# Spreading the second forget unit's steps, and the last x tile normalised on another engine

## The diff under test

The long steps 3 to 7 of H1 move from (`hq`, 0) steps 2, 4, 6 and H1 steps 3, 7 to (`hq`, 0) steps 2, 5 and H1 steps 0, 4, 7. The first pair's score work moves one step later with them: `scores0` to step 4, `scores1` and `hg_state` to step 6, and the work of ScalarE and VectorE for it likewise. In the front, ScalarE computes the reciprocal deviations of x two tiles ahead instead of one, and tile 7 is normalised by VectorE, behind `make_bounds`, in one operation that subtracts the mean and multiplies; GpSimd does tiles 0 to 6.

```diff
-PART_AT = {(UNIT_NO["hq", 0], 2): 3, (UNIT_NO["hq", 0], 4): 4, (UNIT_NO["hq", 0], 6): 5, (H1, 3): 6, (H1, 7): 7}
+PART_AT = {(UNIT_NO["hq", 0], 2): 3, (UNIT_NO["hq", 0], 5): 4, (H1, 0): 5, (H1, 4): 6, (H1, 7): 7}
...
-        (0, 3, ("scores0",)), (0, 5, ("scores1", "hg_state")), (0, 7, ("hg_o",)), (1, 4, ("mix",))):
+        (0, 4, ("scores0",)), (0, 6, ("scores1", "hg_state")), (0, 7, ("hg_o",)), (1, 4, ("mix",))):
...
         def turn_x(t):
-            pe.wait_ge(x_normed, t + 1)
+            if t < NT - 1:
+                pe.wait_ge(x_normed, t + 1)
+            else:
+                pe.wait_ge(last_x_normed, 1)
...
         x_rstd(0)
+        x_rstd(1)
         for t in range(NT):
-            if t < NT - 1:
-                x_rstd(t + 1)
+            if t < NT - 2:
+                x_rstd(t + 2)
...
                 elif n == 1:
+                    copy_hq(0)
+                elif n == 2:
                     level_exps(0)
-                    copy_hq(0)
-                elif n == 6:
+                elif n == 7:
                     copy_state("hg_state", 0)
...
         make_bounds()
+        dve.wait_ge(x_rstd_ready, NT)
+        ts(x_in[NT - 1][:], x_in[NT - 1][:], stats[:, 2 * NT - 2:2 * NT - 1], stats[:, 2 * NT - 1:2 * NT], ALU.subtract,
+           ALU.mult).then_inc(last_x_normed, 1)
...
-                if n == 0:
+                if n == 1:
                     level_args(0)
-                elif n in (1, 2):
+                if n in (1, 2):
                     copy_keys(0, 2 * n - 2)
                     copy_keys(0, 2 * n - 1)
-                elif n == 3:
+                elif n == 4:
                     select_scores(0, 0)
-                elif n == 5:
+                elif n == 6:
                     select_scores(0, 1)
...
-        for t in range(NT):
+        for t in range(NT - 1):
             x_norm(t)
```

More of the change, by code:

```diff
@@ L532, in hymba_layer @@
         sem("set_up"), sem("x_stats"), sem("x_normed"), sem("x_turned"), sem("x_placed"))
-    x_rstd_ready = sem("x_rstd_ready")
+    x_rstd_ready, last_x_normed = sem("x_rstd_ready"), sem("last_x_normed")
     smalls_turned, smalls_placed = sem("smalls_turned"), sem("smalls_placed")
```

## The program it belongs to

```python
mod = silu(c) @ w_ada + b_ada
shift, scale, gate = jnp.split(mod, 3, axis=-1)
h = layernorm(x) * (1.0 + scale) + shift
rq, rk, rv, rg, hq, hf, hi, hg = jnp.split(h @ w_in, SPLIT_POINTS, axis=-1)
ret = rmsnorm(retention(rotary(rq), rotary(rk), rv)) * silu(rg)        # 4 heads
hgo = rmsnorm(hgrn2(hq, hf, hi, lb)) * hg_norm_w * silu(hg)            # 8 heads
y = concat([ret, hgo]) @ w_out
out = layernorm(ALPHA * x + gate * y) * ln_w + ln_b
```

## Baseline

| | |
|---|---|
| time, median of 3 executions | 868.7 us (865.99 to 884.07) |
| profiled execution | 866.21 us, slowest core's span 864.4 us |
| spans of the cores | 854.8 to 864.4 us |
| TensorE matmul (PE) busy | 804.3 us, 93% |
| VectorE (DVE) busy | 552.4 us, 64% |
| ScalarE (ACT) busy | 393.9 us, 46% |
| GpSimd (POOL) busy | 200.3 us, 23% |
| granted TensorE clock, core 2 (the slowest) | 0.953 |

### Its profile

How to read it: one execution, slowest core, us unless ns; L and a number is a source line. 1 busy time by engine, 2 the same in 40 slices (tenths; PEclk the granted TensorE clock), 3 DMA queues, 4 the chain that set the end, 5 groups by cost and what they waited for, 6 DMA issues and landing times. The chain is left out here.

```text
span 864.4 us, 12813 instructions; the slowest of 8 cores (854.8 to 864.4 us)
## 1 busy us (share of the span) xinstructions
PE 804.3 (93%) x5009; PEld 725.8 (84%) x5009; DVE 552.4 (64%) x825; ACT 393.9 (46%) x664; POOL 200.3 (23%) x207
## 2 busy tenths in 40 slices
PE   2659999996899999999999999999999999999993
PEld 2648899985799988999888999999998888887882
DVE  4969999566547644237532284455738668774888
ACT  3744544664265312363214633225346556653771
POOL 3510421013202400006000052364110623220340
PEclk9978888988989999999999999999999999999887
DMA  9999999266556535454435444465476465543992
GB/s 274 340 321 333 342 321 302 70 151 175 137 137 154 121 99 135 118 138 112 110 84 137 110 121 112 110 159 126 109 195 185 142 177 169 173 129 89 275 319 97
DMA packets 75372, 149.22 MB, mean 173 GB/s; under 512 B 7448, under 2 KB 24176, under 8 KB 69808
## 3 DMA queue, kind: packets, MB, share of 16 engines
q1 hardware_dynamic: 74368, 146.99, 60.8%
q0 software_dynamic: 224, 1.31, 0.4%
q10 hardware_dynamic: 720, 0.10, 0.1%
HBM read 147.33 MB, written 1.05 MB: 172 GB/s over the span
## 5 line engine op out<-in xcount | busy, mean ns | idle before, releaser
L1663 DVE TENSOR_TENSOR w_low<-w_raw,w_high 128x512 fp32r<-128x512 f32 x229 | 177.2, 807 | 172.0 <-ACT w_high L1217 171.3
L1217 ACT ACTIVATE w_high<-w_raw 128x512 fp32r<-128x512 f32 x242 | 147.1, 627 | 244.4 <-DMA w_raw<-w_pack 243.0
L774 PE MATMUL main<-w_high,h_hi 128*128 128x256 f32 x640 | 183.3, 286 | 0.1
L774 PE MATMUL main<-w_high,h_lo 128*128 128x256 f32 x640 | 181.8, 284 | 0.0
L774 PE MATMUL main<-w_low,h_hi 128*128 128x256 f32 x640 | 181.8, 284 | 0.0
L774 PEld LDWEIGHTS main<-w_high,h_hi 128*128 128x128 f32 x640 | 123.6, 193 | 0.5
L774 PEld LDWEIGHTS main<-w_low,h_hi 128*128 128x128 f32 x640 | 123.7, 193 | 0.3
L774 PEld LDWEIGHTS main<-w_high,h_lo 128*128 128x128 f32 x640 | 123.6, 193 | 0.0
L774 PE MATMUL main<-h_hi,w_high 128*128 128x512 f32 x232 | 95.5, 411 | 7.4 <-DVE h_lo L1672 7.4
L774 PE MATMUL main<-h_lo,w_high 128*128 128x512 f32 x232 | 94.2, 406 | 0.0
L774 PE MATMUL main<-h_hi,w_low 128*128 128x512 f32 x232 | 94.1, 406 | 0.0
(11 more groups left out here) (361 smaller groups left out, 1683.1 us busy)
## 6 DMA issues: line engine op xcount, KB each, us to landing
w_raw<-w_pack SPq DMA_DIRECT2D x224, 256.0 KB, 4.5
ada_in<-w_mod SPq DMA_DIRECT2D x20, 1024.0 KB, 12.8
w_raw<-w_gate SPq DMA_DIRECT2D x64, 256.0 KB, 4.7
x_in<-w_mod SPq DMA_DIRECT2D x12, 1024.0 KB, 11.6
ew_raw<-w_out SPq DMA_DIRECT2D x33, 256.0 KB, 9.3
x_in<-x SPq DMA_DIRECT2D x8, 1024.0 KB, 17.7
x_raw<-x SPq DMA_DIRECT2D x16, 448.0 KB, 5.4
w_raw<-w_out SPq DMA_DIRECT2D x18, 256.0 KB, 10.2
```

The lines of the kernel that those rows point to most:

```text
L774: return nc.tensor.matmul(*a, skip_group_check=True, **k)
L1217: fn(high_of(step), raw_of(step), ACT.Copy).then_inc(w_hi_ready, 1)
L1663: tt(low_of(step), raw_of(step), high_of(step).bitcast(F32), ALU.subtract).then_inc(w_lo_ready["dve"], 1)
```

## Measured

The kernel needs nearly the same time, 0.29% more.

The changed kernel takes 868.19 us, the kernel before 866.12 us (medians of 19 executions each). The ratio is 1.0029, with a 95% interval of 1.0020 to 1.0038: slower by about 2.5 us, well inside the bound of 2% and still clear of the noise. The prediction was 862.7 us, a gain of 6 counted from 868.7 us, the median of the first three executions of the kernel before. Of three of the kernels in the experiments nearly all executions (15 of 16) had pairs of cores at a granted clock of 0.95 or less beside others at 0.97 to 0.99, so these give no time, and their stage is read on the other cores.

What follows compares the result with a forecast made beforehand. TensorE was taken as the bound, busy for 93% of the span. Gains of 1.5 us (front) and 5.5 us (second forget unit) made 7, less 1 for clock: 868.7 - 6 gives 862.7 us, range 856 to 869 us.

Steps and rivals of the forecast that it cites:

- The front: Last x tile normalised by VectorE instead of GpSimd: transposes and first matmul 4 to 5 us earlier, 1.5 us kept.
- the whole 4.75 us: TensorE's idle time before the transposes that follow the last x tile, of which about 1.5 us was counted as gain.
- slack of about 1.5 us: End of the front: last low half of h ready at 157.05 us, taken up by TensorE at 158.70 us.
- The DMA share of 1.02: Between 140 and 150 us, at 302 GB/s: DMA engines full, so the last modulation columns do not land earlier.
- The second forget unit: Long step at the unit's head and even spacing remove most of 9.4 us of TensorE waits; 5.5 us gained.
- 9.4 us in three waits: TensorE's waits in the second forget unit: 4.7 us for kturn's bank, 2.5 us own bank, 2.2 us low half.
- late weights: In the second forget unit, waits fall where own-row steps follow each other without a long step and weights arrive too late.
- even spacing: In the second forget unit, takes most of the waits left after a long step at the head covers the own bank's read.
- that last wait: Second forget unit: GpSimd's level products start a step later, so score matmuls may wait for them some 3 us.
- The clock: Over the kernel, a TensorE that idles less is granted less clock; 1 us taken off the gain.

Runs made afterwards that it cites:

- The spread alone: Spread of the long steps and later score work, with the front as in the kernel before; 862.86 us in one execution against a median of 857.42 us.

## Review

### Why the prediction was wrong

The forecast was 862.7 us, a gain of 6; the kernel became 2 to 2.5 us slower. The main cause: spreading the long steps of the second forget unit (24 matmuls of 512 columns each), and moving its score work a step later, uncovered work of other engines that TensorE now waits for, and put small operations of VectorE ahead of a copy that it waits for. The stage, from TensorE's first own-row matmul of the unit (`hq`, 0) to the first matmul behind the second forget unit, grew from 72.6 to 77.0 us in the mean of the cores. With that part undone and the front part kept, the stage took 72.4 us and the kernel 856.04 us against 857.42 us before on that chip.

**The front, a gain of 1.5 us.** The size held and the way to it did not, so the size is partly luck. The transposes and the first matmul were to come 4 to 5 us earlier; in the mean of the cores the transposes end 2.4 us earlier (46.6 against 49.0 us) and the first matmul starts 1.8 us earlier. VectorE started the tile no earlier than GpSimd had (42.06 against 42.18 us on core 7), so only the shorter operation was won, 1.33 us in place of 3.89 us, and not the whole 4.75 us that TensorE had sat idle. The start of the stage moved from 168.33 to 166.99 us, 1.3 us. The reasoning was that the last low half of h could not come earlier, since the DMA engines were full, and that TensorE would eat its slack of about 1.5 us. In fact that low half is ready at 154.9 us in the mean and not at 156.3, and the slack is where it was, 1.5 us. The last load of modulation weights landed only about 0.5 us earlier (148.7 against 149.2 us); the rest is VectorE. In the kernel before it was busy almost without a break and came to that load 1.1 us after it had landed, in the mean, and 0.6 to 1.7 us after on seven of the eight cores; now it is 0.2 us. So VectorE's own queue ended the front beside the loads, and it moved up when the front's work began earlier; this is read from the traces and was not tested. The DMA share of 1.02 that the forecast used was that of one core: in the window from 140 to 150 us the eight cores had 0.74 to 1.02 before and have 0.84 to 0.98 now.

**The second forget unit, a gain of 5.5 us: the step that failed.** It took the idle time before a matmul as something that belongs to the place where it shows, 9.4 us in three waits on one core (9.0 us in the mean of all), blamed late weights, and let even spacing remove most of it. Only the wait for the own rows' PSUM bank went as forecast (2.4 to 0 us); the 2.2 us for a low half late in the unit stayed at 2.2 us. The rest is other engines' work that some long step covers, and moving the step moves the wait:

- The long step that stood at step 6 of the unit before covered VectorE's scans (4.5 us) and the low halves of weights behind them, which take 1.12 to 1.26 us each while GpSimd multiplies, against 0.62 us otherwise. Moved to the head of the second forget unit, it left 2.5 us of waits in the mean. With the scans left out these fell to 0.5 us and the stage to 73.7 us, so they came from VectorE and not from late weights; with the step back at 6, and the level arguments at step 0 as below, they were gone, and the stage fell by 1.4 to 1.9 us.
- The level arguments, 14 small subtractions that take 2.8 us, were put in front of the copy of the turned keys on VectorE. The wait for that copy grew from 3.1 to 6.4 us, the largest single item. With the arguments at step 0 again it was 4.0 us. The stage got back only 1.5 us of these 2.4 us (77.2 to 75.7 us on cores 2 to 7, against a kernel on the same chip that keeps the order and also has one long step a step earlier); the scores then waited 1.6 us for GpSimd's level products, in place of 0.5 us.
- The forecast named that last wait and gave it 3 us, as something new; on five of the eight cores, though not on the one that it read, the kernel before already had it (0.8 to 2.4 us). In the changed kernel it is 0.5 us, as TensorE arrives too late to meet it; it shows, with 3.1 us, once the other two are taken away. It, with the later scores and the moved step ahead of them, is what is left, 1.9 us of the stage.

These three parts, about 1.4 to 1.9, 1.5 and 1.9 us, make 4.8 to 5.3 us beside the 4.4 us measured in the mean of all cores and 5.4 us on cores 2 to 7. They come from different chips and are not exactly additive.

**The clock.** The forecast took 1 us off because a TensorE that idles less is granted less clock. No run shows that term: with the front part alone the mean granted clock was 0.980, against 0.979 before. In the changed kernel TensorE idled more, and the clock cost more rather than less: the long step at the head of the unit ran at a granted clock of 0.50 behind two waits of 2.10 and 1.53 us and took 8.3 us in place of 5.6 us on core 7, the slowest core. In the mean of all cores the slower matmuls cost 4.2 us in the stage, 0.8 us more than before.

**Open.** How much of the k_tok wait that stays is due to the loads held behind the long step's slot was not separated. With the level arguments at step 0 the wait was 4.0 us with the long step at the head and 2.7 us without it, which fits, but the long step between is also moved relative to everything else. The spread alone gave only one time that can be used, 862.86 against 857.42 us. How much of the last 1.9 us is the later scores and how much the long step ahead of them was not separated.

### What to carry to other kernels

A long run of matmuls is cover: before one is moved, list what the other engines do under it (here 4.5 us of scans and the slowed low halves behind them), and not only what stands at the place where it goes. Where steps of several engines are moved together, compare the order within each engine's own stream, since 2.8 us of small operations ahead of a copy that TensorE waits for cost up to 2.4 us. An idle time on the profile is what is left after the earlier ones; taking one away may only uncover the next, so a forecast counts what the next wait in the chain will be.

### What was not expected of the hardware

VectorE's subtraction of two SBUF operands (128x512) took 0.62 us by itself and 1.26 us each in a row of six while GpSimd multiplied; the slowdown lies in the same 6 us in which TensorE needs the results. In the front a VectorE operation on 128x8 took 1.89 us while GpSimd normalised a tile, and 0.16 us where GpSimd did not work beside it. A DMA share of 0.98 to 1.03 in each 10 us from 50 to 140 us (means of the cores) did not stop the front from moving up by 1.3 us, as VectorE had come to the last load 1.1 us after its landing.
